# Attention scores one projection later, and the last group's mask split between two engines

### What does this kernel compute?

```python
s = jnp.einsum('brnqhd,brnkhd->brnhqk', qs, kb) * (hd ** -0.5)     # own block of 128 queries, own + previous block of keys
dist = qpos[:, :, None] - kpos[:, None, :]
valid = (dist >= 0) & (dist <= w_sub) & (kpos[:, None, :] >= 0)
s = jnp.where(valid[:, None], s, -jnp.inf)
e = jnp.exp(s - m)
o = jnp.einsum('brnhqk,brnkhd->brnqhd', (e / l).astype(v.dtype), vb)
```

### What was edited?

The planned distance from the end of a query projection to its scores grows by 1.8 units for all units but the last two. In the order of the engines this puts the scores behind the next query projection (or, with dilation 16, behind the next step's key projection) where they stood ahead of it; exponentials, mask and sums of the first two groups move with them. In the last group the sums stand 5.7 units behind the scores, where it was 3.4 (4.2 for the last two units), so they come 4.1 units later in the plan, and the output rows (ob, ob_st) with them. There the additive mask is kept for the first pair of heads only; the second pair's half of E is multiplied with the 0/1 mask by VectorE.

```diff
-LAG = 9.4
+LAG = 11.2
...
-                        s = e + (LAG + 1.6 if q < 3 * NT - 1 else 7.0)
-                        ev += [(s, "S", q), (s + 0.5, "ex", q), (s + (4.5 if g else 3.4), "U", q), (s + (5.1 if g else 4.0), "ut", q)]
-                        if g:
-                            ev += [(s + 1.8, "mk", q)]
+                        u = 4.5 if g else 5.7 if q < 3 * NT - 2 else 4.2
+                        s = e + (LAG + 1.6 if q < 3 * NT - 2 else 11.0 if q < 3 * NT - 1 else 7.0)
+                        ev += [(s, "S", q), (s + 0.5, "ex", q), (s + u, "U", q), (s + u + 0.6, "ut", q), (s + 1.8, "mk", q)]
...
-                            ev += [(s - (14.0 if j == 0 else 7.5), "mg_in", j), (s + 4.5, "ob", j), (s + 7.6, "ob_st", j)]
+                            ev += [(s - (14.0 if j == 0 else 7.5), "mg_in", j), (s + u + 1.1, "ob", j), (s + u + 4.2, "ob_st", j)]
...
-                added = i >= 2 * NT
+                added = i >= 2 * NT and pr == 0
...
-                if i < 2 * NT:
+                if i < 2 * NT or pr == 1:
                     pe.wait_ge(k.b_P, i + 1)
                 else:
-                    pe.wait_ge(k.b_E, 2 * i + pr + 1)
+                    pe.wait_ge(k.b_E, 2 * i + 1)
...
-            e = hv(k.E[i % 3][:], 4, 256)
-            dve.tensor_tensor(out=e, in0=e, in1=mask_of(k, i)[:].unsqueeze(1).to_broadcast([128, 4, 256]), op=ALU.mult).then_inc(k.b_P, 1)
+            h0 = 0 if i < 2 * NT else 2
+            e = hv(k.E[i % 3][:], 4, 256)[:, h0:4, :]
+            dve.tensor_tensor(out=e, in0=e, in1=mask_of(k, i)[:].unsqueeze(1).to_broadcast([128, 4 - h0, 256]), op=ALU.mult).then_inc(k.b_P, 1)
```

### What does the profiler show before the change?

The page is one execution under the profiler, slowest core; times in us unless marked ns, Lnnn a source line. Parts: engine busy times, 40 slices in busy tenths (PEclk is TensorE's granted clock), DMA queues, the critical chain, the costliest instruction groups (busy, mean ns, idle before and its releaser), DMA issues.

```text
span 1465.6 us, 26303 instructions; the slowest of 8 cores (1457.6 to 1465.6 us)
## 1 busy us (share of the span) xinstructions
PE 1410.4 (96%) x7308; PEld 704.2 (48%) x7308; DVE 671.7 (46%) x1043; ACT 629.8 (43%) x2170; POOL 737.3 (50%) x753
## 2 busy tenths in 40 slices
PE   4999999999999899899999999999999999999998
PEld 1445554556665455444444444444444444444443
DVE  3646787565666677666323333302302302302554
ACT  4844444467777788677322222231031031033222
POOL 3747777767767677676312212363063063065454
PEclk9999999999999999999999999999999999999999
DMA  9994465936556988989951221779033033002444
GB/s 258 221 185 98 87 123 123 136 81 122 124 110 128 165 173 160 173 156 161 153 126 49 46 66 43 131 128 144 0 58 58 1 58 58 1 15 39 124 120 123
DMA packets 239485, 158.44 MB, mean 108 GB/s; under 512 B 159600, under 2 KB 217072, under 8 KB 239344
## 3 DMA queue, kind: packets, MB, share of 16 engines
q1 hardware_dynamic: 194800, 108.88, 32.3%
q0 software_dynamic: 44544, 47.88, 24.0%
HBM read 148.09 MB, written 19.14 MB: 114 GB/s over the span
## 4 chain that ended last, share of the span: by engine, by line
PE 84%; DMA 4%; DVE 3%; ACT 3%; issue 3%; POOL 2%; SPq 1%; ACTq 0%; DVEq 0%; POOLq 0%
PE pz L941 48%; PE ps L941 24%; PE pt L941 3%; DMA sb_qT<-sb_qkf 2%; PE po L941 2%; ACT sb_E L1463 1%; POOL sb_kf L1809 1%; DMA sb_wk<-w_in 1%; PE ps L1148 1%; PE po L1168 1%; DVE sb_qkf L1625 1%; ACT pz L1433 1%; DVE sb_tA L1612 1%; PE po L1169 1%; PE po L1010 0%
## 5 line engine op out<-in xcount | busy, mean ns | idle before, releaser
L941 PE MATMUL pz<-sb_wb,sb_hT_own 128*128 128x512 bf16 x1384 | 319.4, 379 | 2.4 <-ACT sb_v L1392 1.4
L1778 POOL TENSOR_TENSOR sb_aT<-sb_rl 128x512 bf16<-128x512 f32 x128 | 133.6, 1046 | 242.9 <-ACT sb_rl L1343 242.7
L941 PE MATMUL ps<-sb_wdn,sb_aT 128*128 128x512 bf16 x1024 | 223.6, 379 | 0.0
L941 PE MATMUL pz<-sb_actT,sb_wu 128*128 128x512 bf16 x1024 | 221.8, 379 | 0.9 <-ACT sb_rl L1343 0.9
L1343 ACT ACTIVATE sb_rl<-pz 128x512 f32<-128x512 f32 x128 | 76.4, 597 | 312.4 <-PE pz L941 308.3
L941 PEld LDWEIGHTS pz<-sb_wb,sb_hT_own 128*128 128x128 bf16 x1384 | 149.0, 111 | 128.2 <-issue 4.3
L1702 DVE TENSOR_TENSOR sb_x_t<-ps,sb_x_t 128x512 f32<-128x512 f32 x64 | 44.3, 692 | 264.1 <-PE ps L941 264.1
L941 PEld LDWEIGHTS pz<-sb_actT,sb_wu 128*128 128x128 bf16 x1024 | 100.1, 98 | 121.9 <-issue 1.3
L941 PEld LDWEIGHTS ps<-sb_wdn,sb_aT 128*128 128x128 bf16 x1024 | 100.2, 98 | 120.8
L1899 POOL TENSOR_TENSOR sb_qkf<-sb_tA,sb_tB 128x512 bf16<-128x512 f32 x69 | 98.1, 1422 | 74.6 <-DVE sb_tB L1614 71.5
L1463 ACT ACTIVATE sb_E<-ps,sb_rsK 128x128 bf16<-128x128 f32 x384 | 104.5, 383 | 40.8 <-PE ps L1148 40.8
(11 more groups left out here) (220 smaller groups left out, 2163.4 us busy)
## 6 DMA issues: line engine op xcount, KB each, us to landing
sb_tab<-atabs SPq DMA_DIRECT2D x69, 128.0 KB, 3.9
scr_att<-sb_ut SPq DMA_DIRECT2D x32, 264.0 KB, 3.2
sb_wb<-w_in POOLq DMA_DIRECT2D x8, 1024.0 KB, 22.1
sb_xt<-x_own SPq DMA_DIRECT2D x16, 512.0 KB, 3.9
sb_wu<-w_up POOLq DMA_DIRECT2D x8, 1024.0 KB, 15.2
sb_wdn<-w_down POOLq DMA_DIRECT2D x8, 1024.0 KB, 19.6
y<-sb_ot SPq DMA_DIRECT2D x15, 512.0 KB, 3.0
sb_wb<-w_in POOLq DMA_DIRECT2D x24, 256.0 KB, 5.0
```

Source lines behind the costliest of these rows:

```text
L941: ins = pe.matmul(out, l, r, start=(i == 0), stop=(i == n - 1))
L1778: pool.tensor_tensor(out=k.aT[:, j, tg * 512:(tg + 1) * 512], in0=k.rl1[u % 2][:], in1=k.rl1[u % 2][:], op=ALU.mult).then_inc(k.e_aT, 1)
```

### How fast was the old version?

| | |
|---|---|
| median of 3 runs | 1467.01 us (1464.98 to 1470.31) |
| profiled execution | 1466.67 us, span of the slowest core 1465.6 us (cores 1457.6 to 1465.6) |
| PE busy | 1410.4 us, 96% of the span |
| DVE / ACT / POOL busy | 671.7 / 629.8 / 737.3 us |
| granted TensorE clock | 0.997 to 0.999 of full speed on all cores |
| score products | first at 314.0 us, last at 700.8 us |

### Faster or slower?

Change in run time: +1.3%.

The changed kernel takes 1487.12 us (median of 6 runs) beside 1465.8 us for the kernel before in the same session: 1.0127 times the time, 95% interval 1.0100 to 1.0155. It is slower by about 19 us. The profiled execution of it took 1486.63 us, with spans of 1477.9 to 1485.6 us. Two of the six executions ran with one die at a lower clock (1609.92 and 1705.46 us), as some did for the kernel before and for several experiments too; the ratios leave them out, and where a median holds them only the ratio is to be read.

The account below looks back on a forecast made before the run. TensorE was taken to bound the attention stage, so work or idle time removed there moves the end. Gains 3.4 + 6.0 + 2.2 + 3.0 less 5.0 gave 9.6 us, near 1457.5 us, range 1450 to 1465.

Parts of the forecast that it names:

- 16 additive masks fewer, 3.4 us: Last group, TensorE: 16 of the 32 additive-mask products go, at 0.215 us each, 3.4 us gained.
- Transposed queries late: 6.0 us gained in the first two groups, 2.2 in the last: Score products' waits for transposed queries: one more projection, 1.73 us, per transfer removes 6.0 and 2.2 us.
- The wait for the exponentials in the last group, 3.0 us: Last group's weighted sums: two projections instead of one end 3.0 of 3.4 us of waits for exponentials.
- the new distance of 3.5 us covers it: Last group: VectorE's 16 half masks, about 0.45 us each, fit the new distance; VectorE busy 52.3 of 80 us.
- Two projections between score and sum before and after, so the 2.4 us of mask waits stay in the first groups: Groups other than the last: two projections separate score and sum before and after, so 2.4 us of mask waits stay.
- The 5 us taken back for ScalarE's order and for late transfers: Deduction of 5 us: ScalarE squaring before exponentials brings small waits; nearly full DMA queues keep some transfers late.
- The strongest other side, 1472 us by 0.3 us a unit: Later exponentials delay mask and sums in most of 48 units, 0.3 us each beyond the gain; 1472 us; slower given 0.07.

### Why was the prediction wrong?

Forecast was 1457.5 us, 0.6% faster; measured was a ratio of 1.0127 (1.0100 to 1.0155), about 19 us slower.

The main cause: scores one projection later put the exponentials and the mask of a unit behind work of the other engines for the next projections that they had been ahead of: on ScalarE the squares of the next query projection, on VectorE further table products, and beside them a longer run of GpSimd that the mask has to wait out. The later scores alone, with nothing changed in the last group, made the kernel 1.0113 times the time before (1.0085 to 1.0140), which is nearly all of it. The change of the last group alone gave 1.0094 (1.0071 to 1.0116), by another way, and the two overlap.

Point by point:

- **16 additive masks fewer, 3.4 us.** Right as far as the products go: TensorE was busy 1410.4 us before and 1407.4 us after on the slowest core of each. As mean of the 8 cores only 0.8 us remain (1408.3 and 1407.6); more of TensorE's work now ran at half clock.
- **Transposed queries late: 6.0 us gained in the first two groups, 2.2 in the last.** The first half was right in kind: 7.2 us of such waits (mean of 8 cores) became 3.0, a gain of 4.2. The second failed: in the last group they grew from 1.4 to 7.0 us. The step took the moment of the transfer as given, and only the scores as moved. But a transfer starts when VectorE has scaled the queries, and this came later by itself: in the slow units the scaling took 3.0 us in place of 0.68, and SyncE, which issues the transfers, waited for scaled queries 34.0 us in place of 12.8 on core 5. The longest of TensorE's waits, 3.5 to 5.1 us on all eight cores, came at the last but one unit: with the last query projection moved ahead of the scores before it, TensorE had almost no work left to cover the transfer.
- **The wait for the exponentials in the last group, 3.0 us.** These 3.4 us did go, but 12.0 us of waits for the half mask took their place. The step that failed is "the new distance of 3.5 us covers it", with the busy share of VectorE as its reason. The half mask took 0.41 us; it stood behind the scaling, the additions, the output rows and two table products in VectorE's order, and the exponentials had been ready for 2.4 us when it began.
- **Two projections between score and sum before and after, so the 2.4 us of mask waits stay in the first groups.** This failed too, and cost most: 3.1 us (mean of 8 cores, dilation 16 and 4) became 14.7 us. The count of projections was right, but what the other engines do in them was not looked at. With dilation 16 the exponentials began 1.30 us after the scores in place of 0.60, and the mask waited for a run of three GpSimd operations that ended 3.96 us after the scores, where before one ended 3.2 us after. A unit mostly took 10.45 us in place of 9.7, and the fifteen intervals of that group 8.9 us more in sum.
- **The 5 us taken back for ScalarE's order and for late transfers** named one of the mechanisms (squares ahead of exponentials), but was mis-sized: the new waits of TensorE in attention sum to 30.5 us (23.6 for masks, 5.6 for the last group's transposed queries and 1.3 for the last unit's, which VectorE copies) against 9.2 us of waits that went (4.2 for queries, 3.4 for exponentials and 1.6 for two smaller ones). With TensorE 0.8 us less busy this leaves 20.5 of the 22.3 us by which the spans of the 8 cores grew in the mean. The strongest other side, 1472 us by 0.3 us a unit, had the right mechanism too; the unit's price was 0.78 us with dilation 16.
- **The clock**, which the prediction did not count: behind the long wait at the last but one unit the granted clock fell from 2.4 to 1.2 GHz for 3.4 to 6.8 us on every core. By TensorE's busy time in such stretches this cost an estimated 2.7 us in the last group, against none before.

How far the causes are shown: in the unit with dilation 16, moving one GpSimd operation so that its run ends 0.5 us earlier brought 10.45 to 10.20 us, so GpSimd's hold on the mask is a third of the 0.78. Moving the exponentials ahead of the squares without this brought nothing (10.43 us), and both together 10.04 to 10.44. The last group: cutting GpSimd's run behind the scaling brought the scaling from 2.25 to 1.36 us, the waits for the mask from 12.0 to 7.2 us and the group from 124.8 to 121.2 us. Taking the mask off VectorE, with TensorE's 3.4 us of additive products back, left the group at 123.5 us: 12.0 us of waits for the mask went, but late queries took much of their place (7.0 to 11.7 us). So the half mask is less the cause than a place where the delay shows.

That leaves a ring as the reading: from the sums over the next query projection, VectorE's products, then ScalarE's squares and exponentials on one side and GpSimd's additions on the other, to the mask and the next sums. In the whole change this way takes 10.47 us with dilation 16 (402.28 to 412.75), which is the unit's time; before, the exponentials did not wait for the query projection's work and the unit took 9.7 us with TensorE nearly without waits (2.8 us in the whole group). That it is one ring was read from the timelines. That it gives no more back than a third when two of its members are shortened fits, but more than half of the loss was removed by no kernel here, so its full account stays open. The last three intervals (25.0 us in place of 18.2) hold the wait for the last but one unit's queries, 4.4 us in the mean, and the half clock behind it, an estimated 2.3 us. This was read from the traces; no run removed either.

### What carries over to other kernels?

To place a product later on TensorE is also to move its followers on the other engines behind work that they were ahead of. Before counting projections between producer and consumer, list for each engine what stands between in its order, and what of it becomes ready only then; a free share of 35% on VectorE says nothing on whether a 0.4 us instruction is reached in time. Where a tuned kernel runs in rhythm with GpSimd, look at which VectorE instructions read two SBUF operands, and where GpSimd's runs lie at the new place: here one instruction went from 0.68 to 3.03 us by a shift of its start against GpSimd's run.

### What did the runs show of the hardware?

- A whole mask or a scaling, VectorE operations with two SBUF operands, that was held beside GpSimd ended 0.55 us after a GpSimd operation: 405.90 to 406.45, 411.95 to 412.50, and 412.61 to 413.16 us, in three kernels. So it was, within 0.01 us, with all 246 such operations that took longer than alone in attention of the kernel before, and with 435 of 446 after; the other 11, half masks, ended 0.28 to 0.29 us after. One took 3.03 us through two GpSimd operations in a row.
- Who gets through between two GpSimd operations in a row was not the same. A mask issued 0.95 us into an addition got in behind it, and the following table product took 1.75 in place of 1.27 us; a scaling issued 0.03 us into an addition waited for the product behind it as well. No run told the two apart.
- From the issue of a query transpose to the scores that waited for it, 3.8 to 5.2 us went by on the eight cores at the last but one unit (on core 0 from 704.69 to 709.91 us). The median from issue to landing was 3.7 us from 600 to 700 us in the kernel before.
- In or just behind a wait of 3.5 to 5.1 us TensorE's granted clock fell to 1.2 GHz on all eight cores, for 3.4 to 6.8 us. Six gate products took 2.77 us there and 1.46 us at full clock.
